# Where the lower key tiles' attention weights are formed: in the scores' PSUM bank by VectorE, as for the upper tiles

## The chip, the cores and the metric

The kernel runs on the 8 cores of one Trainium2 chip. Every core runs the same program on its own share of the queries, with no exchange between cores. The metric is the device time in microseconds of the slowest core. Each core has five engines with a queue of their own: TensorE (PE: matrix products and transposes, its weight loads shown apart as PEld), VectorE (DVE), ScalarE (ACT), GpSimd (POOL) and SyncE (SP, which here issues every DMA). Each works through its queue in order; semaphores order one engine against another.

## The reference

One layer of a hybrid decoder, 2048 tokens, width 1024. The input is normalised, projected, and goes through three parallel groups (a gated spatial unit, stick-breaking attention with 8 heads of 64, a pooling mixer); the heads are normalised, projected out and added to the input; a gated MLP with a short convolution follows, then a last norm. The change is in the stick-breaking attention, of which this is computed for one block of queries:

```python
z = jnp.einsum('bhtd,bhsd->bhts', qb, k).astype(jnp.float32) * (HEAD_DIM ** -0.5)
mask = (s_idx[None, :] < t_idx[:, None])[None, None]
log_1m = jnp.where(mask, jax.nn.log_sigmoid(-z), 0.0)
tail = lax.cumsum(log_1m, axis=3, reverse=True) - log_1m
log_a = jax.nn.log_sigmoid(z) + tail
att = jnp.where(mask, jnp.exp(log_a), 0.0)
out = jnp.einsum('bhts,bhsd->bhtd', att, v.astype(jnp.float32))
```

The weight of key s is sigmoid(z) at s times the product of sigmoid(-z) over all later keys before the query. The kernel calls sigmoid(z) the gate and the running product of sigmoid(-z), taken from the last key backwards, the keep.

## The kernel before

**Tiles and units.** A core owns two blocks of 128 queries: an early one (block 0) and a late one (block 1), each with two tokens of halo in front. The 2048 keys are swept from the end in 8 tiles T = 7 to 0 of 256 keys. Tiles 7 to 4 (HALF and up) concern only the late block, so one unit there is a pair of heads; tiles 3 to 0 concern both blocks, so one unit is one head with both blocks side by side. Each tile begins with a small unit for the halo tokens of all heads (32 rows). That makes 5 units in each upper and 9 in each lower tile, 56 in all. Unit n has a score bank `z[n % 2]` in PSUM (two banks) and a slot of `keep` and of `gate` in SBUF (a ring of 3).

**One unit, step by step.** PE multiplies queries and keys into z (`scores`, L1843 for heads and L1849 for the halo). ACT takes two sigmoids (`gates`). DVE runs the product backwards over the keys (`scan`, one scan per block: L1385, and L1383 for the late block of a lower tile), starting from the value that POOL carried over from the tile above (`bring_carry` L818, saved by L824). The gate and the shifted keep are multiplied (`weigh`). PE transposes the result into a `turned` bank (`turn`, L1862), ACT and DVE split it into a high and a low part (L1080 and L1402, `low_att`), PE multiplies with the values into the single bank `y_acc` (`multiply_v`, L1878 and L1881), and DVE adds that to the head's sum (`add_y`, L1429).

**The two ways to weigh.** `weighed_in_bank(n)` chooses between them. For the upper tiles ACT writes sigmoid(-z) to `keep` in SBUF first (L1064) and then turns the bank itself into sigmoid(z) (L1065); the scan runs in place in SBUF, and DVE multiplies the bank with the keep (L1396). For the lower tiles ACT writes sigmoid(z) to `gate` in SBUF first (L1069) and then turns the bank into sigmoid(-z) (L1070); the scan reads the bank and writes `keep`, and POOL multiplies `keep` and `gate` in SBUF (L830).

**What sets the order.** The order on each engine is written out by hand, one loop over n on each, with fixed lags: a unit is transposed two steps after its scores (TURN_LAG) and multiplied with the values four steps after (AV_LAG). Between the units stand the projections of keys and values for the tile two further down (L212 to L214 on `proj`, done by `project`; `scale_k` L1348, `low_k` L806 and `low_v` L1354 finish them, and SP moves the keys to their place, L637), the split of the inputs (POOL, `low_x` L780), and the token norms (`mean_tokens` L1332, `spread_rms` L1340). Tile 0 has no projections left beside it. In their place come the pooling mixer, the gated unit (`gate_a` L1570 and L1573 on DVE) and the first head norms: `sum_heads` (L2004, PE), `head_means` (L1542, DVE), `inverse_heads` (L878 and L879, POOL), `spread_heads` (L1551 and L1552, DVE) and `turn_heads` (L2025, PE). `low_o` (L1577, DVE) splits the output weights. The first `inverse_heads` stands behind the last unit's work in POOL's queue.

**Bank and slot reuse.** The scores of unit n wait, in the lower tiles, for the scan of unit n-2, because the scan is the last reader of the bank. The weighing is the last reader in the upper tiles, and there they wait for that.

Of the kernel before, what the change touches and what calls it, by code (L numbers as in the profile page):

```python
# [49 lines left out]
HALF = NT // 2  # L50
HALO_UNIT = ()
UNITS = [(T, heads) for T in range(NT - 1, -1, -1)
         for heads in [HALO_UNIT, *([(2 * p, 2 * p + 1) for p in range(NHB // 2)] if T >= HALF else [(h,) for h in range(NHB)])]]
# [118 lines left out]

def weighed_in_bank(n):

    return UNITS[n][0] >= HALF


def turn_step(X):
# [188 lines left out]
def build(nc, io):  # L367
    m = memory(nc)
    with ExitStack() as ctx:
# [388 lines left out]
        def _(pool):  # L758
# [61 lines left out]
            def weigh(n):  # L820

                r, w = rows(n), parts(n)
                pool.wait_ge(scan_done, n + 1)
                pool.tensor_copy(carry_of(n), m["keep"][0:r, n % RING, 0:w, 0]).then_inc(carried, 1)  # L824
                if weighed_in_bank(n):
                    return
                pool.wait_ge(gate_done, n + 1)
                pool.wait_ge(carry_in, n + 1)
                g = m["gate"][0:r, n % RING, 0:w]
                pool.tensor_tensor(g, m["keep"][0:r, n % RING, 0:w, 1:TW + 1], g, ALU.mult).then_inc(weighted, 1)  # L830
# [148 lines left out]
        def _(act):  # L979
# [71 lines left out]
            def gates(n):  # L1051

                r, w = rows(n), parts(n)
                act.wait_ge(scores_done, n + 1)
                if n == 0:

                    act.wait_ge(w_split, W_END)
                    act.wait_ge(q_moved, 32)
                zz = z[n % 2][0:r, 0:w * TW].rearrange("p (b t) -> p b t", b=w)
                if weighed_in_bank(n):  # L1060
                    if n >= RING:
                        act.wait_ge(weighted, n - RING + 1)
                        act.wait_ge(carried, n - RING + 1)
                    act.activation(m["keep"][0:r, n % RING, 0:w, 0:TW], zz, ACT.Sigmoid, scale=-1.0).then_inc(keep_done, 1)  # L1064
                    act.activation(zz, zz, ACT.Sigmoid).then_inc(gate_done, 1)  # L1065
                    return
                if n >= RING:
                    act.wait_ge(turned_done, n - RING + 1)
                act.activation(m["gate"][0:r, n % RING, 0:w], zz, ACT.Sigmoid).then_inc(gate_done, 1)  # L1069
                act.activation(zz, zz, ACT.Sigmoid, scale=-1.0).then_inc(keep_done, 1)  # L1070
# [225 lines left out]
        def _(dve):  # L1296
# [71 lines left out]
            def scan(n):  # L1368
                T, heads = UNITS[n]
                r, w = rows(n), parts(n)  # L1370
                if n == FIRST[T]:
                    dve.wait_ge(here_ready, NT - T)
                dve.wait_ge(keep_done, n + 1)
                dve.wait_ge(carry_in, n + 1)
                keep = m["keep"][0:r, n % RING]
                start = m["here"] if heads else m["halo_here"]
                if n >= RING:
                    dve.wait_ge(weighted, n - RING + 1)
                for x in range(w):
                    back, before = keep[:, x, 0:TW][:, ::-1], keep[:, x, TW:TW + 1]  # L1380
                    first = back if weighed_in_bank(n) else z[n % 2][0:r, x * TW:(x + 1) * TW][:, ::-1]
                    if heads and T < HALF and part_block(n, x) == 1:
                        s = dve.tensor_tensor_scan(back, first, back if weighed_in_bank(n) else start[:, ::-1], before, ALU.mult, ALU.bypass)  # L1383
                    else:
                        s = dve.tensor_tensor_scan(back, first, start[:, ::-1], before, ALU.mult, ALU.add)  # L1385
                s.then_inc(scan_done, 1)
# [871 lines left out]
```

## Time and profile before

| | |
|---|---|
| time, median of 3 runs | 597.33 us (597.17 to 598.8) |
| profiled execution | 597.11 us, its slowest core 5 with a span of 595.2 us |
| spans of the 8 cores | 589.1 to 595.2 us |
| busy on core 5 | PE 560.6 us (94%), DVE 394.7 (66%), ACT 316.1 (53%), POOL 296.7 (50%) |
| mean granted TensorE clock | 0.969 to 0.982 of full speed |
| upper tiles (7 to 4) on core 5 | about 76 to 207 us |
| lower tiles (3 to 0) on core 5 | about 207 to 352 us, tile 0 from 318 us |

The profile is of one execution on its slowest core. Busy time of an engine says how much of a stretch it worked, not what made the others wait; for that there are the waits, and the chain of work that ended last. The engines overlap their own consecutive instructions a little, so the distance from one start to the next (here called a slot) is often shorter than the printed duration. A line of the timeline gives start, duration, engine, source line, operation, and in brackets the idle time ahead of it with what ended it.

### The profile page before, as it was taken

Reading aid. Unit: us, or ns where it says so; the run is one execution under the profiler, and the core shown is the slowest. Engines: PE = TensorE matmul, PEld = TensorE weight load, DVE = VectorE, ACT = ScalarE, POOL = GpSimd, SP = SyncE. Lnnn points to the kernel's source line nnn. Section 1 sums busy time; section 2 is a strip of 40 time slices with the busy share of each in tenths; the row PEclk is TensorE's granted clock in tenths of the full one; section 3 lists DMA queues with packets and bytes.
Section 4 is the critical chain, followed back from the end, with each engine's and each line's share of the span. In section 5 each row is a group of like instructions: output and inputs, shape, how many; then the busy total and the mean of one; then the engine's idle time right before and its main releaser. Section 6 shows DMA issues by size and latency. Waiting matters only on the chain.

```text
span 595.1 us, 11186 instructions; the slowest of 8 cores (589.1 to 595.2 us)
## 1 busy us (share of the span) xinstructions
PE 560.6 (94%) x4164; PEld 531.2 (89%) x4164; DVE 394.7 (66%) x676; ACT 316.1 (53%) x594; POOL 296.7 (50%) x319
## 2 busy tenths in 40 slices
PE   5997899699999999999999999999999999999995
PEld 4997788598989979899998878989999999999994
DVE  3979726768476679856767886766667676664442
ACT  5584456354353555565454764545766766454330
POOL 5634147534141427547354567573987988600000
PEclk7998899799999999999999997998999999999997
DMA  8669563416152442415022323663776746035601
GB/s 240 194 203 251 151 212 99 123 54 148 49 115 98 94 121 71 111 51 120 6 59 50 144 72 106 206 196 95 255 236 222 248 163 229 39 97 196 191 5 72
DMA packets 34741, 80.20 MB, mean 135 GB/s; under 512 B 6528, under 2 KB 15104, under 8 KB 34560
## 3 DMA queue, kind: packets, MB, share of 16 engines
q1 hardware_dynamic: 34688, 79.49, 45.0%
q8 instruction: 34, 0.56, 0.4%
q14 instruction: 19, 0.16, 0.1%
HBM read 68.45 MB, written 1.05 MB: 117 GB/s over the span
## 4 chain that ended last, share of the span: by engine, by line
PE 60%; issue 9%; DMA 8%; POOL 7%; DVE 6%; ACT 5%; SPq 4%; POOLq 0%; DVEq 0%; ACTq 0%
PE proj L212 8%; PE proj L214 8%; PE proj L213 8%; PE turned L212 6%; PE turned L213 6%; PE turned L214 6%; DMA k_t<-k_tmp 4%; SPq L637 3%; PE z L212 3%; PE z L214 3%; PE z L213 3%; DMA x_tok<-in_x_tokens 3%; POOL gate L830 2%; PE z L1849 2%; POOL k_tmp L806 2%
## 5 line engine op out<-in xcount | busy, mean ns | idle before, releaser
L212 PE MATMUL proj<-x_hi,wk_hi 128*128 128x256 f32 x256 | 75.1, 294 | 4.4 <-DVE wk_lo L1308 3.4
L958 POOL TENSOR_TENSOR up_lo<-up_raw,up_hi 128x1024 fp32r<-128x1024 f32 x28 | 68.2, 2447 | 20.6 <-ACT up_hi L1223 20.4
L213 PE MATMUL proj<-x_lo,wk_hi 128*128 128x256 f32 x256 | 73.0, 285 | 0.0
L214 PE MATMUL proj<-x_hi,wk_lo 128*128 128x256 f32 x256 | 72.9, 285 | 0.0
L824 POOL COPY carry<-keep 128x2 f32<-128x2 f32 (+1 forms) x56 | 10.4, 186 | 108.8 <-DVE keep L1385 54.4
L212 PE MATMUL proj<-wv_hi,x_hi 128*128 128x512 f32 x128 | 53.4, 417 | 2.2 <-DVE wv_lo L1308 2.2
L212 PEld LDWEIGHTS proj<-x_hi,wk_hi 128*128 128x128 f32 x256 | 49.5, 193 | 5.3 <-DVE wk_lo L1308 3.7
L214 PE MATMUL proj<-wv_hi,x_lo 128*128 128x512 f32 x128 | 50.8, 397 | 0.0
L213 PE MATMUL proj<-wv_lo,x_hi 128*128 128x512 f32 x128 | 50.7, 396 | 0.0
L780 POOL TENSOR_TENSOR x_lo<-x_raw,x_hi 128x512 fp32r<-128x512 f32 x30 | 38.6, 1292 | 23.0 <-ACT x_hi L1010 23.0
L213 PEld LDWEIGHTS proj<-x_lo,wk_hi 128*128 128x128 f32 x256 | 49.6, 194 | 0.0
L213 PE MATMUL turned<-g_lo,wd_hi 128*128 128x256 f32 x176 | 49.5, 281 | 0.0
L214 PE MATMUL turned<-g_hi,wd_lo 128*128 128x256 f32 x176 | 49.5, 281 | 0.0
L212 PE MATMUL turned<-g_hi,wd_hi 128*128 128x256 f32 x176 | 49.5, 281 | 0.0
L214 PEld LDWEIGHTS proj<-x_hi,wk_lo 128*128 128x128 f32 x256 | 49.5, 193 | 0.0
L1402 DVE TENSOR_TENSOR att<-turned,att 128x512 fp32r<-128x512 f32 x48 | 32.3, 673 | 16.4 <-ACT att L1080 16.4
L830 POOL TENSOR_TENSOR gate<-keep,gate 128x512 f32<-128x512 f32 (+1 forms) x36 | 41.1, 1141 | 0.2 <-issue 0.2
L1069 ACT ACTIVATE gate<-z 128x512 f32<-128x512 f32 (+1 forms) x36 | 20.6, 571 | 38.8 <-PE z L1843 33.9
L806 POOL TENSOR_TENSOR k_tmp<-k_tmp 128x512 fp32r<-128x512 f32 x16 | 21.8, 1367 | 31.8 <-ACT k_tmp L1038 31.7
L212 PE MATMUL z<-x_hi,up_hi 128*128 128x260 f32 x128 | 36.6, 286 | 0.8 <-DVE x_lo L1669 0.8
L1724 DVE TENSOR_TENSOR wd_lo<-wd_raw,wd_hi 128x1408 fp32r<-128x1408 f32 x16 | 28.3, 1805 | 12.9 <-ACT wd_hi L1266 12.9
L213 PE MATMUL z<-x_lo,up_hi 128*128 128x260 f32 x128 | 36.1, 282 | 0.0
(314 smaller groups left out, 1930.3 us busy)
## 6 DMA issues: line engine op xcount, KB each, us to landing
up_raw<-in_w_up SPq DMA_DIRECT2D x30, 512.0 KB, 4.8
wd_raw<-in_w_down SPq DMA_DIRECT2D x16, 704.0 KB, 6.1
w_raw<-in_w_first SPq DMA_DIRECT2D x17, 512.0 KB, 7.3
k_t<-k_tmp SPq DMA_DIRECT2D x64, 128.0 KB, 2.4
x_raw<-in_x_tiles SPq DMA_DIRECT2D x28, 256.0 KB, 3.0
x_tok<-in_x_tokens SPq DMA_DIRECT2D x14, 512.0 KB, 3.8
up_raw_more<-in_w_up SPq DMA_DIRECT2D x14, 512.0 KB, 4.4
wo_raw<-in_w_o SPq DMA_DIRECT2D x8, 512.0 KB, 4.0
```

The costliest lines, as they stand in the source:

```text
L212: pe.matmul(out, sh, mh, start=first and i == 0, stop=False)
L213: pe.matmul(out, sh, ml, start=False, stop=False)
L214: mm = pe.matmul(out, sl, mh, start=False, stop=last and i == n - 1)
L637: sp.dma_start(dst, src).then_inc(k_moved, 16)
L780: pool.tensor_tensor(x_low(X)[:, ks, 0:w], x_raw(X, q), x_high(X)[:, ks, 0:w].bitcast(F32), ALU.subtract).then_inc(xlo_done, 1)
L806: pool.tensor_tensor(low.bitcast(F32R), low, k_parts(e)[:, 0], ALU.subtract).then_inc(k_split, 1)
L830: pool.tensor_tensor(g, m["keep"][0:r, n % RING, 0:w, 1:TW + 1], g, ALU.mult).then_inc(weighted, 1)
L958: pool.tensor_tensor(m["up_lo"][:, i % 4], up_raw(i).rearrange("p (k f) -> p k f", k=KD), m["up_hi"][:, i % 4].bitcast(F32), ALU.subtract) ...
L1069: act.activation(m["gate"][0:r, n % RING, 0:w], zz, ACT.Sigmoid).then_inc(gate_done, 1)
L1402: dve.tensor_tensor(att_columns(r, 1, own), turned[r % 2][:].rearrange("p (c t) -> p c t", t=P), att_columns(r, 0, own).bitcast(F32), ALU. ...
L1724: dve.tensor_tensor(m[f"wd_lo{dc % 2}"][:, fs], m["wd_raw"][:, dc % 2].rearrange("p (f d) -> p f d", f=NF)[:, fs], m[f"wd_hi{dc % 2}"][:, ...
L1849: mm = pe.matmul(zz[0:HALO_ROWS, 0:TW], q_halo(h, a), k_t[T % 2][:, h], start=h == a == 0, stop=h == NHB - 1 and a == 1)
```

## The change

`weighed_in_bank` answers True for every unit:

```diff
--- before.py
+++ after.py
@@ -172,7 +172,7 @@
 
 def weighed_in_bank(n):
 
-    return UNITS[n][0] >= HALF
+    return True
 
 
 def turn_step(X):
```

So the 36 units of the lower tiles take the other branch on four engines. ACT takes sigmoid(-z) first and into SBUF, sigmoid(z) second and in place. DVE scans in place in SBUF: the early block with `keep` and the query mark `here` as inputs, the late block with `keep` alone, and then multiplies bank and keep. POOL keeps only its two small copies for the carry. PE's instructions stand as before, but the scores of unit n wait for the weighing of unit n-2 and no longer for its scan.

VectorE's queue in tile 0, around its last scan (`wo_lo` is the split of the output weights, `y_stat` the head means). Before:

```order
L1577 TENSOR_TENSOR wo_lo<-wo_raw,wo_hi 128x1024
L1429 TENSOR_TENSOR y_sb<-y_sb,y_acc 128x260
L1385 SCALAR_TENSOR_TENSOR keep<-z,keep,here 128x256
L1383 SCALAR_TENSOR_TENSOR keep<-z,keep,here 128x256
L1402 TENSOR_TENSOR att<-turned,att 128x4x128
L1542 TENSOR_SCALAR y_stat<-misc 128x4 x2
```

VectorE's queue at the same place now:

```order
L1577 TENSOR_TENSOR wo_lo<-wo_raw,wo_hi 128x1024
L1429 TENSOR_TENSOR y_sb<-y_sb,y_acc 128x260
L1385 SCALAR_TENSOR_TENSOR keep<-keep,here 128x256
L1383 SCALAR_TENSOR_TENSOR keep<-keep 128x256
L1396 TENSOR_TENSOR gate<-z,keep 128x512
L1402 TENSOR_TENSOR att<-turned,att 128x4x128
L1542 TENSOR_SCALAR y_stat<-misc 128x4 x2
```

One instruction is added behind each pair of scans, ahead of the split of an earlier unit's weights, and the scans no longer read the bank z.

GpSimd's queue at the end of tile 0, from its third last unit to the first head norm (`y_stat`). Before:

```order
L824 COPY carry<-keep 128x2
L830 TENSOR_TENSOR gate<-keep,gate 128x512
L818 COPY keep<-carry 128x2
L824 COPY carry<-keep 128x2
L830 TENSOR_TENSOR gate<-keep,gate 128x512
L824 COPY carry<-keep 128x2
L830 TENSOR_TENSOR gate<-keep,gate 128x512
L878 TENSOR_TENSOR y_stat<-y_stat,minus_half 128x4 x2
```

GpSimd's queue at the same place now:

```order
L824 COPY carry<-keep 128x2
L818 COPY keep<-carry 128x2
L824 COPY carry<-keep 128x2 x2
L878 TENSOR_TENSOR y_stat<-y_stat,minus_half 128x4 x2
L879 TENSOR_TENSOR y_stat_halo<-y_stat_halo,minus_half 2x2x4
```

The multiplication is gone from GpSimd, so the head norm stands directly behind the copy of the last unit's carry.

## Rows read from the trace of the kernel before

**Rows 1.** Engines' busy time in four stretches of core 5: start:end, length, each engine's busy.
```profile
207.00:246.00 39.00, 38.40 (x276) 35.62 (x277) 31.53 (x60) 21.99 (x50) 20.77 (x32) 1.00 0.41 108
281.00:318.00 37.00, 37.00 (x270) 34.63 (x268) 24.96 (x43) 17.39 (x42) 17.50 (x31) 1.00 0.20 44
329.00:351.00 22.00, 20.00 (x166) 18.28 (x164) 21.39 (x42) 16.61 (x37) 13.30 (x22) 1.00 0.31 112
351.00:367.00 16.00, 15.68 (x78) 13.22 (x77) 9.95 (x27) 5.47 (x10) 12.11 (x10) 0.57 0.34 101
```

**Rows 2.** The chain that ended last, its end in tile 0.
```profile
346.73 1.14 POOL gate L830
347.87 2.34 POOL y_stat L878 x2
```

**Rows 3.** The costliest groups on the page, GpSimd's weighing.
```profile
L830 POOL TENSOR_TENSOR gate<-keep,gate 128x512 f32<-128x512 f32 (+1 forms) x36 | 41.1, 1141 | 0.2 <-issue 0.2
```

**Rows 4.** Timeline of tile 0, VectorE.
```profile
327.14 0.75 DVE L1354 SCALAR_TENSOR_TENSOR v_t<-proj,rcol,v_t 128x512 fp32r<-128x512 f32 x1 [1.31 <-ACT v_t L1048]
...
328.14 0.74 DVE L1385 TENSOR_TENSOR_SCAN keep<-z,keep,here 128x256 f32<-128x256 f32 x1
...
329.89 0.74 DVE L1385 TENSOR_TENSOR_SCAN keep<-z,keep,here 128x256 f32<-128x256 f32 x1
...
331.19 0.67 DVE L1402 TENSOR_TENSOR att<-turned,att 128x512 fp32r<-128x512 f32 x1
...
334.37 0.75 DVE L1385 TENSOR_TENSOR_SCAN keep<-z,keep,here 128x256 f32<-128x256 f32 x1 [0.22 <-ACT z L1070]
...
343.08 1.76 DVE L1577 TENSOR_TENSOR wo_lo<-wo_raw,wo_hi 128x1024 fp32r<-128x1024 f32 x1
...
345.10 0.74 DVE L1385 TENSOR_TENSOR_SCAN keep<-z,keep,here 128x256 f32<-128x256 f32 x1
...
348.13 1.20 DVE L1577 TENSOR_TENSOR wo_lo<-wo_raw,wo_hi 128x1024 fp32r<-128x1024 f32 x1
349.26 0.41 DVE L1429 TENSOR_TENSOR y_sb<-y_sb,y_acc 128x260 f32<-128x260 f32 x1
...
351.84 0.52 DVE L1551 COPY head_spread<-y_stat 128x256 f32<-128x256 f32 x2 [0.85 <-POOL y_stat_halo L879]
```

**Rows 5.** Timeline behind tile 0, TensorE.
```profile
349.82 0.71 PE L1881 MATMUL y_acc<-att,v_t 128*128 128x260 f32 x4 [0.91 <-DVE y_sb L1429]
...
352.74 0.44 PE L2025 MATMUL z<-ident,head_spread 128*128 128x128 f32 x2 [0.32 <-DVE head_spread_halo L1552]
```

**Rows 6.** Timeline of an upper tile, two units that are weighed on VectorE.
```profile
169.67 2.38 DVE L1385 TENSOR_TENSOR_SCAN keep<-keep,here 128x256 f32<-128x256 f32 x2
170.16 1.34 POOL L806 TENSOR_TENSOR k_tmp<-k_tmp 128x512 fp32r<-128x512 f32 x1 [3.63 <-ACT k_tmp L1038]
...
173.83 1.38 DVE L1385 TENSOR_TENSOR_SCAN keep<-keep,here 128x256 f32<-128x256 f32 x2
...
175.25 0.69 DVE L1396 TENSOR_TENSOR gate<-z,keep 128x512 f32<-128x512 f32 x1
...
175.85 1.06 DVE L1365 TENSOR_SCALAR here<-key_index,query_at 128x256 bf16<-128x256 bf16 x1
```

**Rows 7.** Timeline of tile 3, the second half of tile 2's keys.
```profile
232.24 0.76 DVE L1332 TENSOR_SCALAR meansq<-tok_mean 128x2 f32<-128x2 f32 x1
...
235.14 1.30 DVE L1340 COPY spread<-rcol 128x256 f32<-128x256 f32 x1
...
236.36 0.68 DVE L1348 TENSOR_TENSOR k_tmp<-proj,rstd_bc 128x512 f32<-128x512 f32 x1
...
239.10 2.51 SPq L637 DMA_DIRECT2D k_t<-k_tmp  x4
```

**Rows 8.** DMA issues on the page, and TensorE where tile 2 begins.
```profile
k_t<-k_tmp SPq DMA_DIRECT2D x64, 128.0 KB, 2.4
...
244.38 2.09 PE L1849 MATMUL z<-k_t,q_halo 128*32 128x256 f32 x16
```

## The prediction

> **What bounds the kernel now.** I read the table of stretches first, because the lower tiles are two different things [rows 1]. The columns are PE, PEld, DVE, ACT, POOL and then the granted clock. In tiles 3 to 1 PE is busy without a hole (37.00 of 37 us in tile 1, 38.40 of 39 in tile 3) while DVE has 25 to 31.5: PE's projections set the pace there. In tile 0, between 329 and 351 us, it is the other way round: DVE is busy 21.39 of 22 us and PE 20.00. Whatever the change puts on DVE has room in tiles 2 and 1, little in tile 3, and none in tile 0.
>
> Next the chain of waits. Through tile 0 it runs along POOL: at its end stand the last weighing, 1.14 us, and behind it the inverse root of the head means, 2.34 us [rows 2]. That looks as if POOL's weighing were on the path. It is the one view that must not be taken alone, since the chain follows an engine's queue where it finds no other cause. So I went to the timeline of DVE [rows 4]. It has the seven last units' scans between 328.14 and 345.10; I find one wait between 328.14 and 349.26, the 0.22 us at 334.37. POOL's 36 weighings cost 41.1 us in all [rows 3], but POOL finishes each inside the time that DVE needs for the rest of the unit.
>
> **The change part by part.** *ACT* takes the same two sigmoids of the same size in the other order. The scan may start one sigmoid earlier; where DVE never waits that is worth at most the 0.22 us at 334.37, and in tiles 3 to 1 it falls into time in which PE sets the pace. *POOL* loses 36 instructions. Nobody gains directly but the head norm at the end: DVE stood 0.85 us for POOL at 351.84 [rows 4]. *PE* waits with the scores of unit n for the weighing of unit n-2. In tiles 3 to 1 PE comes back to the same bank two units later, at 37 us for nine units some 8 us, so the wait is covered; in tile 0 PE follows DVE anyway.
>
> *DVE* gets 36 weighings, 32 of them of 128x512. The price of a unit can be read from the upper tiles, which already work so [rows 6]. An undisturbed pair of scans starts at 173.83, the weighing at 175.25, the next instruction at 175.85: 2.02 us. In tile 0 a pair of scans starts at 329.89 and the next instruction at 331.19: 1.30 us [rows 4]. The difference is 0.72 us a unit. From below it is 0.60, the weighing's slot alone, if the gap that the scan's end leaves ahead of it closes; from above 0.81, if the weighing's full 0.69 us counts. I take 0.72, which is measured in this form.
>
> *Tile 0.* DVE waits 1.31 us for ACT at 327.14, which swallows what is late before. From 328.14 on seven units add 7 x 0.72 = 5.04 us ahead of the addition at 349.26. Against it: the wait of 0.22 us goes, and the split at 343.08, which took 1.76 us beside a POOL weighing where its twin at 348.13 takes 1.20, gets 0.56 shorter. That leaves 4.26 us at 349.26. From there the path goes over PE: its product at 349.82 had waited for just this addition, and the head sums, one more product and the first turned head norm at 352.74 follow in PE's order [rows 5]. PE there waited 0.32 us for the spread norms, which depend on POOL; POOL's inverse root now starts right behind the last scan's carry, is ready before DVE gets to it, and that wait goes. So 4.26 - 0.32 = 3.94 us arrive at the turned head norm, behind which PE is busy 15.68 of 16 us [rows 1] and gives nothing back. Bounds: 7 x 0.60 less all reliefs and another 0.3 us from the gated unit's steps, 2.8; 7 x 0.81 less 0.22 and 0.32, 5.1.
>
> *Tile 3.* Here DVE must keep one appointment: the second half of tile 2's keys. DVE scales it at 236.36, SP issues its four moves from 239.10 for 2.51 us [rows 7]; the last, issued near 241.0, lands 2.4 us later, at 243.4, and PE wants it at 244.38 [rows 8]. About 0.95 us are to spare. Ahead of 236.36 the weighings of two units cannot hide (1.44 us; the earlier ones fall into DVE's waits).
>
> The scans also change their inputs from bank and mark to keep and mark, both in SBUF. The upper tiles show what that does beside POOL: the pair at 169.67 took 2.38 us and not 1.38, with POOL's subtraction at 170.16 running for 1.34 us; the second scan came only when POOL had ended [rows 6]. One such meeting, with the same subtraction for the first half of the keys, falls on a scan here: 1.0 us. What goes is the same kind of collision of the small steps at 232.24 and 235.14 (0.76 and 1.30 us beside POOL's work), some 1.2 us. Delay 1.44 + 1.0 - 1.2 = 1.25, less 0.95 to spare: PE loses about 0.3 us, which does not come back. Bounds 0 (no meeting) and 2.5 (two meetings, no relief: 1.44 + 2.0 - 0.95).
>
> The Trainium skill, in "SBUF — State Buffer", section "SBUF: two separate sides", says that a VectorE instruction with two SBUF inputs and a GpSimd one that reads SBUF take a shared port pair in turn, whole instructions at a time, so that one blocks. By that rule, with which the pair at 169.67 agrees, tile 3 costs the 0.3 us; if the scans met nothing there it would cost nothing. Tile 1 has such meetings too, but there DVE is idle for 12 us, of which nine weighings take 6.5; tile 2 I take as alike.
>
> *Sum.* 3.94 + 0.3 = 4.2 us on the profiled execution's span of 595.2, to which 1.9 us outside belong (597.11 us). The median of the runs is 0.22 us above that execution, so 597.33 + 4.2 = 601.5 us. With the bounds, 2.8 + 0 to 5.1 + 2.5: 600.1 to 604.9.
>
> **The rivals.** *POOL was the pace (faster).* The chain is right, and each unit of tile 0 is as long as POOL's weighing makes it. For it: the chain itself, and the 0.85 us that DVE waits for POOL. Then nine units gain 1.14 - 0.72 us [rows 3], 3.8 us: 593.5 us; or at the least the 0.85 us at the end, 596.5. It decides if DVE has 0.72 us of idle time per unit in tile 0; the stretch shows 0.6 us in 22. Against it: exactly that.
>
> *Hidden after all (no change).* DVE's 97% counts overlapping instructions, and PE with 20.00 of 22 is close behind; if the two take turns on the path, a weighing on DVE partly fills the time in which DVE would have stood for PE. I give it two of the seven units' weighings on the path, +1.2: 598.5 us. For it: PE's wait at 349.82 is only 0.91 us [rows 5]. Against: the timeline shows no wait of DVE for PE from 328.14 to 349.26.
>
> *The clock falls once more (slower still).* From 351 to 367 the granted clock is 0.57 of full speed, which as a mix of its two levels, 1.2 and 2.4 GHz, is some 13.8 of 16 us at the lower [rows 1]; ahead of it PE had begun to wait. The longer tile 0 has more such waits. A further stretch of that length takes 6.9 us of PE's work; the wider tile (22 + 5 us for 20 us of work) covers about half. +3.5 on top: 605 us. Against it: nothing in tile 0 shows a PE wait over 1 us.
>
> **How the numbers follow.** I give the forecast (601.5, its own range 600.1 to 604.9) 58%, the clock 14%, the hidden case 18%, POOL's pace 10%. About 0.3%, 1.8 us, is what a measurement of this kernel tells from no change; so 595.5 and 599.1 are the borders. Faster is nearly all of POOL's pace, 0.08; within the borders the hidden case and the weak end of POOL's, 0.18; slower the rest, 0.74. The range of 598.0 to 605.5 leaves out POOL's pace and the worst of the clock.
>
> **What would show it.** In the profile of the changed kernel: a slot of about 2.0 us from the scans' start to behind the weighing in tile 0, DVE without a hole from its start there, the turned head norm some 4 us later than 352.74; PE without holes through tiles 2 and 1; PE idle under 1 us at the start of tile 2; scan pairs of 2.4 us where POOL subtracts. Wrong would be: DVE idle in tile 0 (then POOL or PE set the pace), PE waiting for the weighing in tiles 3 to 1, or a new stretch at the lower clock before 350 us.

## The result, and the profile of the changed kernel

The changed kernel took 605.03 us in the median of four runs (601.78, 604.26, 605.8 and 613.34; in the last two cores ran slower at a lower clock, so it is left out of the ratio, and so are two such cores of one profile below, of which six are read). Against the kernel before, 597.33 us, the ratio is 1.0106 with a 95% interval of 1.0076 to 1.0136: slower by 6.3 us, 4.5 to 8.1. Run once more with the experiments it came out at 1.0102 (1.0059 to 1.0145).

GpSimd is freed as the diff says, and the kernel is slower all the same. On the page, the lines that answer to [rows 3]: GpSimd's weighing is gone, VectorE's has 56 instructions (36 more than before), and the scans now all read SBUF.

```profile
PE 559.0 (93%) x4164; PEld 529.5 (88%) x4164; DVE 411.4 (69%) x712; ACT 315.9 (53%) x594; POOL 256.7 (43%) x283
...
L1385 DVE TENSOR_TENSOR_SCAN keep<-keep,here 128x256 f32<-128x256 f32 x64 | 50.6, 812 | 2.2 <-POOL p_t L867 1.4
...
L1396 DVE TENSOR_TENSOR gate<-z,keep 128x512 f32<-128x512 f32 (+1 forms) x56 | 36.5, 652 | 1.9
```

The page is that of core 3, the slowest this time; the rows of before were those of core 5, so the comparison goes on core 5, whose stages lie some 2 us earlier than in the run before. The stretches that answer to [rows 1], same columns (start:end, length, PE, PEld, DVE, ACT, POOL, granted clock, DMA):

```profile
205.00:244.00 39.00, 38.51 (x277) 35.73 (x278) 35.45 (x67) 21.89 (x50) 12.19 (x24) 1.00 0.39 106
279.00:316.00 37.00, 37.00 (x270) 34.63 (x269) 29.55 (x52) 17.30 (x42) 7.99 (x22) 1.00 0.20 44
327.00:349.00 22.00, 17.93 (x144) 16.11 (x142) 21.60 (x44) 14.21 (x32) 3.15 (x14) 1.00 0.26 101
```

In tiles 3 and 1 VectorE takes 3.9 to 4.6 us more and PE is as full as before. In tile 0 VectorE was full and stays full, and PE falls from 20.00 to 17.93 of 22 us: here the time is lost. VectorE's timeline there, core 5, answering to [rows 4]:

```profile
325.04 0.75 DVE L1354 SCALAR_TENSOR_TENSOR v_t<-proj,rcol,v_t 128x512 fp32r<-128x512 f32 x1 [0.87 <-ACT v_t L1048]
...
331.17 0.74 DVE L1385 TENSOR_TENSOR_SCAN keep<-keep,here 128x256 f32<-128x256 f32 x1
331.82 0.73 DVE L1383 TENSOR_TENSOR_SCAN keep<-keep 128x256 f32<-128x256 f32 x1
332.58 0.69 DVE L1396 TENSOR_TENSOR gate<-z,keep 128x512 f32<-128x512 f32 x1
333.19 0.68 DVE L1402 TENSOR_TENSOR att<-turned,att 128x512 fp32r<-128x512 f32 x1
...
344.67 1.20 DVE L1577 TENSOR_TENSOR wo_lo<-wo_raw,wo_hi 128x1024 fp32r<-128x1024 f32 x1
...
349.90 1.20 DVE L1577 TENSOR_TENSOR wo_lo<-wo_raw,wo_hi 128x1024 fp32r<-128x1024 f32 x1
351.03 0.41 DVE L1429 TENSOR_TENSOR y_sb<-y_sb,y_acc 128x260 f32<-128x260 f32 x1
...
352.68 0.49 DVE L1551 COPY head_spread<-y_stat 128x256 f32<-128x256 f32 x2
```

The slot from the first scan to behind the weighing is 333.19 - 331.17 = 2.02 us. PE's timeline in the same tile, core 5, only the rows at which it waited, and the first of the turned head norms (to [rows 5]):

```profile
328.30 0.71 PE L1843 MATMUL z<-k_t,q_t 128*128 128x256 f32 x4 [0.88 <-DVE gate L1396]
...
330.80 0.71 PE L1843 MATMUL z<-k_t,q_t 128*128 128x256 f32 x4 [0.47 <-DVE gate L1396]
...
333.42 0.71 PE L1843 MATMUL z<-k_t,q_t 128*128 128x256 f32 x4 [0.94 <-DVE gate L1396]
...
344.88 1.46 PE L2004 MATMUL misc<-head_sel,y_sq 128*128 128x2 f32 x16 [1.58 <-DVE y_stat_halo L1543]
...
349.51 0.71 PE L1881 MATMUL y_acc<-att,v_t 128*128 128x260 f32 x4 [0.31 <-DVE y_sb L1429]
...
351.58 0.72 PE L1881 MATMUL y_acc<-att,v_t 128*128 128x260 f32 x4 [0.92 <-DVE y_sb L1429]
...
354.04 0.38 PE L2025 MATMUL z<-ident,head_spread 128*128 128x128 f32 x2
```

Every wait is for VectorE. With one of 0.22 us at 334.35 they come to 5.32 us. Before, TensorE waited 0.15, 0.82, 0.91 and 0.32 us in this tile, 2.20 in all, once for GpSimd's weighing:

```profile
331.20 0.66 PE L1862 MATMUL turned<-ident,gate 128*128 128x128 f32 x4 [0.82 <-POOL gate L830]
```

So that one wait for GpSimd is gone, and the waits have grown by 3.1 us in all. A ruler that hardly varies from run to run is the time from the start of a tile's halo scores on PE to that of the next tile's, and in tile 0 to the first turned head norm. In both profiles, and on every core but for single hits of up to 0.6 us, tile 2 takes 36.2 and tile 1 35.9 us. Tile 0 took 36.24 to 36.37 us on all eight cores before. Now it takes 39.67 and 39.69 on the two cores whose clock does not fall in it (1 and 5), and 40.7 to 42.7 on the other six. This "length of tile 0" is read in all experiments.

### The profile page after: what moved, and what is told of

The parts are those of the page before. It is cut to its first block, busy times and chain, and to the rows that moved or that the text cites. A ratio compares the mean times of both kernels' runs of the same rounds, so it can differ in the third digit from the quotient of the medians.

```text
span 600.0 us, 11186 instructions; the slowest of 8 cores (590.6 to 600.0 us)
## 1 busy us (share of the span) xinstructions
PE 559.0 (93%) x4164; PEld 529.5 (88%) x4164; DVE 411.4 (69%) x712; ACT 315.9 (53%) x594; POOL 256.7 (43%) x283
## 4 chain that ended last, share of the span: by engine, by line
PE 60%; DVE 9%; DMA 9%; issue 7%; ACT 6%; POOL 4%; SPq 4%; DVEq 0%; POOLq 0%; ACTq 0%
PE proj L212 8%; PE proj L214 8%; PE proj L213 8%; PE turned L212 5%; PE turned L213 5%; PE turned L214 5%; DMA k_t<-k_tmp 4%; SPq L637 3%; PE z L1849 3%; PE z L212 3%; DMA x_tok<-in_x_tokens 3%; PE z L213 3%; PE z L214 3%; PE turned L1862 2%; PE z L1843 2%
## 5 line engine op out<-in xcount | busy, mean ns | idle before, releaser
L1064 ACT ACTIVATE keep<-z 128x512 f32<-128x512 f32 (+1 forms) x56 | 31.6, 564 | 73.4 <-PE z L1843 55.6
L1385 DVE TENSOR_TENSOR_SCAN keep<-keep,here 128x256 f32<-128x256 f32 x64 | 50.6, 812 | 2.2 <-POOL p_t L867 1.4
L806 POOL TENSOR_TENSOR k_tmp<-k_tmp 128x512 fp32r<-128x512 f32 x16 | 23.0, 1442 | 39.1 <-ACT k_tmp L1038 39.0
L1396 DVE TENSOR_TENSOR gate<-z,keep 128x512 f32<-128x512 f32 (+1 forms) x56 | 36.5, 652 | 1.9
```

What stands on the lines that cost most here:

```text
L806: pool.tensor_tensor(low.bitcast(F32R), low, k_parts(e)[:, 0], ALU.subtract).then_inc(k_split, 1)
L1396: dve.tensor_tensor(m["gate"][0:r, n % RING, 0:w], zz, m["keep"][0:r, n % RING, 0:w, 1:TW + 1], ALU.mult).then_inc(weighted, 1)
```

## The experiments

The theory: VectorE's queue paces tile 0, so a weighing more per unit there is the whole loss. Rivals: the scans' new form, the bank that is held longer, the clock, or tiles 3 to 1. All times are compared with runs of the kernel before that were made beside them. The changed kernel again, the form alone, "splits later, mean early" and "before, splits later" ran at a mean granted clock of 0.92 to 0.94, at which the kernel before takes 611.55 us; there the ratio and the length of tile 0 are to be read.

| kernel | length of tile 0, us (cores) | time against before, 95% |
|---|---|---|
| before; again | 36.2 to 36.4 (16) | 1.0005 (0.9981 to 1.0030) |
| changed | 39.7 (2), 40.7 to 42.7 (6) | 1.0106 (1.0076 to 1.0136) |
| changed, again | 39.7 (4), 41.2 to 42.2 (4) | 1.0102 (1.0059 to 1.0145) |
| tiles 3 to 1 alone | 36.0 to 36.1 (8) | 1.0006 (0.9982 to 1.0030) |
| tile 0 alone | 39.7 (5), 40.7 to 42.1 (3) | 1.0076 (1.0050 to 1.0102) |
| last four units alone | 37.8 (2), 38.8 to 40.8 (6) | 1.0042 (1.0020 to 1.0064) |
| weighed twice | 46.2 to 46.4 (7), 47.6 | 1.0165 (1.0139 to 1.0190) |
| form of the scans alone | 38.1 to 38.2 (8) | 1.0027 (1.0007 to 1.0048) |
| outside the bank | 39.7 (3), 40.7 to 42.7 (3) | 1.0076 (1.0052 to 1.0099) |
| mean early | 39.6 to 39.7 (3), 41.0 to 41.3 (5) | 1.0069 (1.0046 to 1.0093) |
| both splits behind the tile | 39.1 (2), 42.1 to 42.7 (6) | 1.0173 (1.0150 to 1.0195) |
| splits later, mean early | 38.5 to 39.0 (8) | 1.0090 (1.0064 to 1.0116) |
| before, splits later | 35.8 (7), 36.5 | 1.0051 (1.0027 to 1.0074) |

**Where it is lost.** Three parts of the change by themselves.

```diff
 def weighed_in_bank(n):
-    return True
+    return UNITS[n][0] >= 1
```

> The change for tiles 3 to 1 alone (27 units); tile 0 stays with GpSimd's weighing. Theory (VectorE sets the pace in tile 0, and nowhere else in the lower tiles): no difference to the kernel before, 597.0 to 598.0 us; each core's stretch from tile 3's start to tile 0's first scores 109.1 to 109.5 us as before, tile 0 from its first scores to the turned head norm 36.3 us as before. Rival A (scans that read SBUF twice lose time to GpSimd's subtractions in tiles 3 to 1, or PE waits for the weighing there): half of the loss or more stays, 600 us or above. Rival B (the loss is one of the clock over the whole lower half, wherever the work is moved): also above 599, with a mean granted clock below that of the kernel before.

596.88 us, 1.0006 of before. 27 weighings more on VectorE and the scans' new form cost nothing there; both rivals fall. Tile 3, where 0.3 us were forecast, takes 37.0 to 37.1 us as before.

```diff
-    return True
+    return UNITS[n][0] >= HALF or UNITS[n][0] == 0
```

(VectorE's `weigh` also waits for the unit before where GpSimd weighed that.)

> The change for tile 0 alone (9 units; tiles 3 to 1 stay with GpSimd; VectorE's first weighing of tile 0 waits for GpSimd's last one). Theory (VectorE's pace in tile 0): the whole loss, as the changed kernel, 601 to 605 us, tile 0 from its first scores to the turned head norm 39.5 us on a core whose clock does not fall in it (36.3 before) and 40.5 to 42.5 where it does. Rival A (tiles 3 to 1 carry it): 598 to 600.

601.07 us, 1.0076; the length of tile 0 is 39.67 on five cores, to the hundredth that of the whole change. The loss is tile 0's.

```diff
-    return True
+    return UNITS[n][0] >= HALF or n >= NU - 4
```

(With the same wait for the unit before.)

> The last four units of tile 0 alone are weighed by VectorE. Theory (each unit costs VectorE's path the 0.6 us that a weighing occupies it, 0.72 by the forecast, and GpSimd, free sooner, gives back up to 0.85 at the head norm and 0.56 at the wo_lo split): 4 x 0.6 = 2.4 less 0.3 to 1.4, so +1.0 to +2.1 us on a core without a clock fall in the tile: 598.3 to 599.8. Rival C (a threshold: only once all units are VectorE's does PE follow it): within 0.5 us of the kernel before. Rival D (the loss is in the clock that falls in tile 0 after PE's waits): the same +3 or more as with all units if the clock falls as early, else nothing.

598.88 us, +2.5 by the ratio with an interval of 1.2 to 3.8, too wide to tell from the 1.0 to 2.1 expected. Tile 0 on the two cores without the lower clock is 37.8, +1.45, in the middle of that. No threshold: four units cost 1.45, nine 3.4. PE's waits of 1.64, 0.30 and 0.92 us (core 6) are those of the whole change; its three for the weighing are not there.

**What a weighing costs when nothing covers it.**

```diff
+                if UNITS[n][0] == 0:
+                    dve.tensor_tensor(gate(n), zz, keep(n), ALU.mult).then_inc(weighed_once, 1)
+                    dve.wait_ge(weighed_once, n - FIRST[0] + 1)
                 dve.tensor_tensor(gate(n), zz, keep(n), ALU.mult).then_inc(weighted, 1)
```

> The changed kernel with each weighing of tile 0 done twice on VectorE (the second waits for the first). Theory (VectorE is saturated in tile 0 and PE's slack is used up by the first weighing): the second costs its whole slot, 0.65 to 0.75 us for each of eight heads, so tile 0 from its first scores to the turned head norm goes from 39.67 to 44.5 to 45.7 us, against only 3.4 us that the first weighings cost. Rival (the first weighing's cost is mostly a changed wait of PE for the bank, not VectorE's time): 2 to 3.5 us more, 41.5 to 43.

606.23 us; tile 0 is 6.5 to 6.8 us longer on seven cores than with one weighing on a core without the lower clock, beyond the 4.8 to 6.0 expected. Here, though, the lower clock begins in the tile on all eight cores (granted clock over the tile 0.85 to 0.93), so not all of that is the weighing's. VectorE's timeline of core 7 has one unit's two weighings, and the two waits behind the last unit that came on top:

```profile
334.44 0.69 DVE L1398 TENSOR_TENSOR gate<-z,keep 128x512 f32<-128x512 f32 x1
335.17 0.69 DVE L1400 TENSOR_TENSOR gate<-z,keep 128x512 f32<-128x512 f32 x1
335.77 0.68 DVE L1406 TENSOR_TENSOR att<-turned,att 128x512 fp32r<-128x512 f32 x1
...
354.85 0.43 DVE L1433 TENSOR_TENSOR y_sb<-y_sb,y_acc 128x260 f32<-128x260 f32 x1 [0.33 <-PE y_acc L1885]
356.33 0.69 DVE L1406 TENSOR_TENSOR att<-turned,att 128x512 fp32r<-128x512 f32 x1 [1.06 <-ACT att L1081]
```

A second weighing is a slot of 0.73 us (334.44 to 335.17); seven on the path make 5.1, as the theory has it and half as much again as the 3.4 of the first ones. The other 1.4 on this core are the two waits, in a stretch in which PE had the lower clock (mean 0.79 from 344 to 360 us on this core). The reliefs that the first weighings found (below) are used up once.

**Is it the form, or the bank?** The change moves the scans into SBUF and holds the bank until the weighing. First the form by itself, with GpSimd weighing as before (operands shortened here and below):

```diff
+ act.activation(keep(n), zz, Sigmoid, scale=-1.0).then_inc(keep_done, 1)
  act.activation(gate(n), zz, Sigmoid).then_inc(gate_done, 1)
- act.activation(zz, zz, Sigmoid, scale=-1.0).then_inc(keep_done, 1)
  # the scans run in place in keep; scores(n) waits for gate_done of n - 2
```

> Of the change only the form of the scans: ScalarE writes sigmoid(-z) into keep in SBUF first and the gate into SBUF second, VectorE's scans run in place in SBUF, GpSimd still weighs. Theory L (a scan with both inputs in SBUF and a GpSimd operation on SBUF hold each other up for whole instructions; in tile 0 GpSimd weighs for 1.14 us beside each pair of scans): pairs of 2.0 to 2.5 us instead of 1.30 in tile 0, +0.7 to +1.1 us a unit there, so 601 to 605 us. Rival M (the form costs nothing, the weighing on VectorE is all of the loss): 596.5 to 597.5, pairs of 1.38 us.

613.08 us, 1.0027: theory L in kind, not in size. Tile 0 is 1.8 us longer on all eight cores, not 6. VectorE and GpSimd in tile 0 of this kernel, core 0:

```profile
328.73 0.74 DVE L1392 TENSOR_TENSOR_SCAN keep<-keep,here 128x256 f32<-128x256 f32 x1
328.83 1.62 POOL L835 TENSOR_TENSOR gate<-keep,gate 128x512 f32<-128x512 f32 x1 [0.21 <-issue]
...
329.39 1.60 DVE L1390 TENSOR_TENSOR_SCAN keep<-keep 128x256 f32<-128x256 f32 x1
...
331.20 1.19 POOL L835 TENSOR_TENSOR gate<-keep,gate 128x512 f32<-128x512 f32 x1
...
331.50 1.43 DVE L1392 TENSOR_TENSOR_SCAN keep<-keep,here 128x256 f32<-128x256 f32 x1
```

A scan that meets GpSimd's multiplication ends 0.54 us after that does (330.99 after 330.45, 332.93 after 332.39), as if it ran only when GpSimd is done. The same multiplication beside scans that read the bank, in the kernel before, left the pairs at 1.30 us. The Trainium skill, "SBUF — State Buffer", section "SBUF: two separate sides", says that a VectorE operation with two SBUF inputs and a GpSimd one that reads SBUF exclude each other for whole instructions; the trace agrees. Only four of the units' pairs meet it, for 0.4 to 0.9 us each: elsewhere in the tile VectorE has other work when GpSimd starts. The change itself pays none of this in tile 0, since it takes GpSimd's work away with it.

Then the bank: as the change, but in tiles 3 to 0 ScalarE writes both sigmoids to SBUF, and PE may overwrite the bank once the second is done.

```diff
- act.activation(zz, zz, ACT.Sigmoid).then_inc(gate_done, 1)
+ act.activation(gate(n), zz, ACT.Sigmoid).then_inc(gate_done, 1)
- dve.tensor_tensor(gate(n), zz, keep(n), ALU.mult).then_inc(weighted, 1)
+ dve.tensor_tensor(gate(n), gate(n), keep(n), ALU.mult).then_inc(weighted, 1)
- pe.wait_ge(weighted, n - 1)
+ pe.wait_ge(gate_done, n - 1)
```

> The changed kernel with the gate outside the bank in tiles 3 to 0: ScalarE writes both sigmoids to SBUF, VectorE scans and weighs there as in the changed kernel, and PE's scores wait only for the second sigmoid of the unit two before, not for its weighing. Theory (VectorE's time paces tile 0): PE's three waits for the weighing (0.88, 0.47 and 0.94 us) turn into waits for other things that VectorE delivers late; tile 0 from its first scores to the turned head norm 39.0 to 39.7 us and the time as the changed kernel's. Rival (the bank that is now held until the weighing is what costs): tile 0 37.4 to 38.2 us and 1.5 to 2.3 us off the changed kernel's time.

601.72 us, 1.0076; tile 0 39.65 to 39.70 on three of the six cores, as in the changed kernel. The rival falls. (The time holds 1 us of tile 3 besides, which takes 38.0 to 38.2 us here; the section on the prediction comes back to it.) PE's waits on core 7 have changed their names and not their sum: 0.54 + 0.90 + 1.40 = 2.84 us where the bank gave 0.88 + 0.47 + 0.94 + 0.22 = 2.51.

```profile
336.43 0.63 PE L1873 MATMUL turned<-ident,gate 128*128 128x128 f32 x4 [0.54 <-DVE att_halo L1416]
...
339.30 0.74 PE L1892 MATMUL y_acc<-att,v_t 128*128 128x260 f32 x4 [0.90 <-DVE att L1413]
...
342.36 0.72 PE L1892 MATMUL y_acc<-att,v_t 128*128 128x260 f32 x4 [1.40 <-DVE y_sb L1440]
```

**Can PE's largest wait be taken away?** The 1.58 us for the first mean of the head sums:

```diff
+                if last_step(n) == 7:
+                    head_means(0)
                 if n < NU:
                     scan(n)
...
-                if step in (7, 8):
-                    head_means(step - 7)
+                if step == 8:
+                    head_means(1)
```

> The changed kernel with one small step moved: VectorE forms the first mean of the head sums ahead of the seventh head's scan instead of behind its weighing. Theory (1.58 us of PE's new waiting in tile 0 is for this step, which merely stands behind the longer unit): tile 0 from its first scores to the turned head norm 38.5 us (39.67 with the change, 36.3 before), nothing lost behind it; the time 1 us below the changed kernel, +0.5 to +0.9% of the kernel before. Rival (VectorE's queue as a whole is late, so PE only waits elsewhere): 39.3 to 39.7 us.

601.09 us, 1.0069; tile 0 39.64 to 39.66. My theory here was wrong and the rival right: the 1.58 us are gone, and PE waits for VectorE two rows further on instead (core 7; 0.76 + 1.12 + 0.91 where there were 1.58 + 0.31 + 0.92).

```profile
349.27 0.72 PE L1883 MATMUL y_acc<-att,v_t 128*128 128x260 f32 x4 [0.76 <-DVE y_sb L1429]
...
352.44 0.72 PE L1883 MATMUL y_acc<-att,v_t 128*128 128x260 f32 x4 [1.12 <-DVE y_sb L1429]
...
354.50 0.71 PE L1883 MATMUL y_acc<-att,v_t 128*128 128x260 f32 x4 [0.91 <-DVE y_sb L1429]
```

**Can VectorE be relieved?** Its two splits of the output weights stand in tile 0's queue with 1.13 us each. In all three tries they were moved; in the second with the early mean, in the third on the kernel before.

```diff
-                if step in (7, 9):
-                    low_o((step - 7) // 2)
                 if step == 11:
                     spread_heads(0)
+                    low_o(0)        # first try; second and third: low_o(0) at step 9,
+                    low_o(1)        # low_o(1) at step 12 behind head_means(2)
```

> The changed kernel, with VectorE's first two splits of the output weights (wo_lo, 1.13 us each in its queue) moved out of tile 0 to behind the first spread of the head norms. Theory (VectorE's queue is the path through tile 0): the turned head norm comes 2.2 us earlier than in the changed kernel (39.5 to 37.3 us behind the first scores where the clock does not fall), and the time falls by about 2, to 601 to 603 us, unless PE later stands for the split weights, which the profile would show as PE waiting for wo_lo. Rival E (PE and its wait for y_acc set the pace, VectorE only looks full): no change against the changed kernel, 603 to 605.

> The changed kernel with three of VectorE's small steps in tile 0 placed elsewhere: the first mean of the head sums ahead of the seventh head's scan instead of behind its weighing, the first split of the output weights two units later, the second behind the last unit. Theory (where VectorE is late it holds PE up at three places: 1.58 us for the mean, 0.31 and 0.92 us behind the splits): these waits go, tile 0 from its first scores to the turned head norm 37.0 to 37.7 us (39.7 with the change where the clock does not fall, 36.3 before), the time some 2 us below the changed kernel. Rival (as with both splits behind the last unit, the output weights come late and PE stands for them later): no gain or worse, with a wait of PE of 1 us or more for y_lo or wo_lo between 355 and 375 us.

> The kernel before with the two splits of the output weights placed as in the run above (the first two units later, the second behind the last unit). Theory (PE is only just behind VectorE in tile 0 of the kernel before: it waits there 0.91 us behind the second split and 0.32 for the spread norms, and has no other wait from 331 us on): at most 1.2 us gained, 595.6 to 596.6. Rival (VectorE's queue is the only path): 2.3 to 2.9 us gained, 594 to 595. Rival (the weights come late): 597 or above.

606.51 us (1.0173), 616.51 (1.0090), 614.22 (1.0051). The first two were expected to gain 2 us on the changed kernel and did not: the first is slower than it, the second (1.0090 against 1.0102) cannot be told from it. The third was to gain up to 1.2 on the kernel before and lost. Tile 0 does shorten: 39.67 to 39.1, to 38.5, and 36.3 to 35.8. The second try is the clearest. One split, 1.13 us, has left the tile there (the other only moved within it), and against the early mean alone, 39.65, 1.1 us of it arrive: VectorE's queue is the path. In the first both have left, 2.26 us, and 0.6 arrive, because others are close behind: VectorE then stands twice for ScalarE, 0.74 us each (core 0), and TensorE still 1.61 us for the mean. In the third some 1.7 us of VectorE's time have left (the split beside GpSimd was the longer one) and 0.5 arrive.

Behind tile 0 all that is gone again, by the rival of lateness: on core 0 PE stands 2.32, 3.07 and 2.92 us for the low part of the head outputs. In the third (core 0, SP, ScalarE and PE; VectorE's late split starts at 353.03):

```profile
354.26 8.01 SPq L716 DMA_DIRECT2D wo_raw<-in_w_o  x3
...
357.45 1.06 ACT L1159 ACTIVATE wo_hi<-wo_raw 128x1024 fp32r<-128x1024 f32 x1 [3.74 <-DMA wo_raw<-in_w_o]
...
358.68 0.90 ACT L1164 ACTIVATE y_hi<-y_t,g_mix 128x260 fp32r<-128x260 f32 x2
...
359.86 0.36 PE L212 MATMUL z<-y_hi,wo_hi 128*128 128x260 f32 x1 [2.92 <-DVE y_lo L1562]
```

The split frees one of two buffers of raw weights; only then, at 354.26, does SP ask for the next piece. Late, ScalarE stands for that DMA, the head outputs' high part stands behind it in ScalarE's queue, VectorE's low part behind that, and PE 2.92 us behind all of them. What looked like filler has an appointment through SP's queue. The experiments gave no version that beats the kernel before.

**How much is chance.** The changed kernel and the kernel before once more, without an edit.

> The changed kernel once more, beside the others on one chip. Theory (the loss is tile 0's alone, as with the change in tile 0 alone): the same as that one within the error, +0.5 to +1.0% of the kernel before. Rival (tiles 3 to 1 add to it): +1.1% or more, with PE idle in tiles 3 to 1 on most cores.

618.21 us, 1.0102, between the theory's 1.0 and the rival's 1.1%. Tiles 3 to 1 take 37.0 to 37.1, 36.1 to 36.2 and 35.9 to 36.2 us on all cores, so they add nothing here either.

> The kernel before against itself, with a second profile of all eight cores. It shows what a ratio of no change looks like (0.997 to 1.003 expected) and how far the cores of one execution lie apart. Theory (the change's part of every core's time is tile 0's 3.4 us, or more where the lower clock falls into the tile; the rest of the measured 4.5 to 6 us is that the slowest of eight cores is drawn from a wider spread): tile 0 within 0.3 us of 36.3 on all cores, no lower clock in it, 231 to 236 us behind it, slowest core 2 to 4 us above the mean. Rival (the stretch behind tile 0 is shorter in the changed kernel for a reason of its own): 233 us or more behind it on all cores.

597.37 us, 1.0005. In this second profile of before, tile 0 is 36.26 to 36.32 on all cores, 230.4 to 235.8 us follow from its end to the start of PE's last product (231.0 to 236.5 in the first), and the slowest core is 4.4 us above the mean (2.6 in the first, 4.8 in the changed kernel's). The rival falls with 230.4. Against the expectation, the lower clock does begin in tile 0 on two cores (granted clock 0.98 over the tile), as on two in the first profile, in its last 1.5 us. That the spread of the cores is wider after the change is not shown by this.

## Why the prediction was right, and where its terms were off

**Place and direction: right.** Tile 0, VectorE without a hole (21.60 of 22 us), nothing in tiles 2 and 1, slot 2.02 us as forecast to the hundredth, no wait left for GpSimd's inverse root (the spread at 352.68 shows none). What ScalarE's other order does by itself, no run shows. PE's new wait for the weighing of unit n-2 is covered in tiles 3 to 1; in tile 0 it shows with 0.88, 0.47 and 0.94 us and costs nothing by itself, since outside the bank tile 0 is as long. The change in tile 0 alone repeats the loss, in tiles 3 to 1 alone it is nothing.

**The tile 0 term, 3.94: measured 3.40 on core 5 and 3.4 on every core whose clock stays up.** Counted from the start of the value split, which comes 10.69 us behind the halo scores in both, the addition behind the second wo_lo split came at 349.26 - 327.14 = 22.12 us before and at 351.03 - 325.04 = 25.99 now: +3.87 where 4.26 was forecast. The seven slots came as forecast; what was too short is the list of reliefs. It had the wo_lo split beside GpSimd's weighing (1.76 to 1.20, which came as forecast) and missed its smaller like, in the timeline of VectorE before:

```profile
339.03 0.72 DVE L1573 TENSOR_TENSOR y_t<-s_b,u 128x260 f32<-128x260 f32 x1
...
340.30 0.43 DVE L1573 TENSOR_TENSOR y_t<-s_b,u 128x260 f32<-128x260 f32 x1
```

The first of the two gate products has both inputs in SBUF and ran beside GpSimd's weighing; it now takes 0.43 like its twin, 0.29 us less; the rest is a gap of 0.1 us ahead of the scan at 336.69 that closed. From the addition to the head norm the relief was 0.47 and not 0.32 (3.48 us before, 3.01 now).

**The tile 3 term, 0.3: measured 0.** The second half of tile 2's keys is scaled 7.26 us ahead of PE's halo scores on core 5, 8.02 before: 0.76 us late, within the 0.95 to spare. The forecast of 1.25 had a scan held up by GpSimd's subtraction for the first half, ahead of the scaling. That meeting came, but the scan was first and GpSimd gave way (its subtraction at 227.91 took 1.64 us, 1.29 before). The one that held VectorE up came with the second half, behind the scaling, and made there the pair of 2.4 us that was to be seen. Core 5, all engines:

```profile
235.03 0.68 DVE L1348 TENSOR_TENSOR k_tmp<-proj,rstd_bc 128x512 f32<-128x512 f32 x1
...
236.45 1.34 POOL L806 TENSOR_TENSOR k_tmp<-k_tmp 128x512 fp32r<-128x512 f32 x1 [1.49 <-ACT k_tmp L1038]
...
236.62 1.71 DVE L1383 TENSOR_TENSOR_SCAN keep<-keep 128x256 f32<-128x256 f32 x1
...
242.29 2.09 PE L1849 MATMUL z<-k_t,q_halo 128*32 128x256 f32 x16
```

The appointment itself is real, and the changed kernel keeps it narrowly. Outside the bank the weighing has both inputs in SBUF, one of them meets the subtraction for the first half and takes 1.60 us instead of 0.69, and then PE stands for the keys, 0.44 to 0.59 us on the six cores, and tile 3 is 1 us longer. Core 7:

```profile
235.44 1.60 DVE L1407 TENSOR_TENSOR gate<-gate,keep 128x512 f32<-128x512 f32 x1
...
250.30 2.06 PE L1860 MATMUL z<-k_t,q_halo 128*32 128x256 f32 x16 [0.55 <-DMA k_t<-k_tmp]
```

There PE starts 7.15 to 7.28 us behind the scaling, hardly less than the 7.26 of the changed kernel. With the form of the scans alone, PE waits up to 0.20 us there and tile 3 takes 37.4 to 37.5. So the wait that was forecast is one that can come, and the changed kernel just escapes it.

**The rivals.** *POOL was the pace* is refuted: without GpSimd's weighing tile 0 is longer, unit for unit. *Hidden after all* has a true part: seven units of 0.72 us, 5.04 in all, cost 3.4 us and not more because waits, collisions and the head norm gave way, 1.64 us where the forecast had 1.10; the second weighings found nothing to give way and cost their 5.1 in full. *The clock* has a true part too, and tile 0 is longer than 39.7 us where it shows. Granted clock from the halo scores to the head norm and for 20 us behind it (the column ahead of the last two), before on core 5:

```profile
316.45:352.74 36.29, 33.84 (x257) 30.36 (x256) 32.15 (x63) 23.47 (x54) 18.96 (x32) 1.00 0.25 88
352.74:372.74 20.00, 20.00 (x110) 17.43 (x110) 11.62 (x31) 7.33 (x12) 12.96 (x10) 0.66 0.26 79
```

and in the changed kernel on core 1 and then on core 6:

```profile
315.46:355.13 39.67, 34.25 (x257) 30.45 (x256) 36.54 (x72) 23.66 (x54) 9.09 (x24) 1.00 0.22 80
355.13:375.13 20.00, 20.00 (x158) 18.08 (x157) 15.37 (x39) 10.48 (x18) 12.67 (x8) 1.00 0.41 129
...
315.23:357.91 42.68, 37.88 (x258) 33.65 (x256) 36.69 (x72) 24.47 (x55) 10.60 (x24) 0.91 0.21 75
357.91:377.91 20.00, 20.00 (x123) 17.11 (x123) 12.72 (x34) 7.20 (x14) 12.09 (x7) 0.77 0.26 80
```

Taken as a mix of the two levels, 1.2 and 2.4 GHz, core 5 before spent 20 x 0.34 / 0.5 = 13.6 us at the lower one, all behind the tile; core 6 after 7.7 us in it and 9.2 behind; core 1 none. Over the eight cores it is not more of it, as the rival had it, but earlier: the lower clock now begins inside the longer tile on six cores, where it began there on two before, in the last 1.5 us (granted clock 0.98). With this one of the prediction's own signs of being wrong came, a stretch at the lower clock before 350 us: on cores 0, 2 and 6 it begins between 346.7 and 349.7 (on core 6 the granted clock is 1.00 from 315.23 to 346.60 and 0.61 from 346 to 349). In the mean of the eight cores PE lost 0.2 us of work to it in tile 0 and 3.7 in the 20 us behind before; 1.5 and 1.2 now (the complement of the clock times the length, summed over the rows of each core). So part is given back: from the end of tile 0 to PE's last product the cores took 231.4 us in the mean, 233.3 and 232.9 in the two profiles before. The mean core is slower by 2.6 us in these profiles, the slowest of eight by 4.8. The slowest after, core 3, also lost 2.44 us in an upper tile, PE standing for keys from the DMA at 148 us; the kernel with tiles 3 to 1 alone had the same on its core 4, so it is no part of the change.

**The time.** 4.2 us were forecast. Tile 0 alone measured 4.5 (3.0 to 6.1), the whole change 6.3 (4.5 to 8.1). The mechanism gives 3.4 of it, and the spans of the single cores, which are kept for every run, show that this arrives: against the runs beside them the mean of the eight cores grew by 0.1 us with tiles 3 to 1 alone, 1.5 with the last four units, 3.0 with tile 0 alone, 4.0 with the changed kernel again and 9.8 with the second weighings (standard errors 0.3 to 0.7); tile 0 grew by 0, 1.45, 3.4, 3.4 and some 10. The rest is the distance of the slowest core from that mean. In runs of the kernel before it is 3.9 to 4.7 us on average; in those of the changed kernel 6.2 (three runs) and 6.7 (five), but with tile 0 alone, the mean early, the second weighings or outside the bank 3.8 to 5.2. Whether these 2 us belong to the change is open. The sum had no term for them, and both of its terms were too large: that the measured time still lies in the range is partly luck.

Why the lower clock begins inside the tile on some cores and behind it on others stays open: the core without any stretch at the lower clock had the same instructions as the others. With two weighings, where PE waits longer still, all eight cores have it inside the tile.

## What to carry to other kernels

Where an engine is full in one stage and idle in the others, ask of each moved instruction in which stage it lands: 27 of 36 cost nothing here, if narrowly, and nine cost everything. The price is a slot on the full engine less the collisions that leave with it; look for all operations with the same two inputs beside the engine that is freed, the small ones too. And an instruction on a full queue is not filler because nobody near it waits: the split that frees a DMA buffer (353.03 in the third try) had its reader 7 us and four queues further on.

## What the runs showed of the hardware that was not expected

The length of a tile repeats to some hundredths of a us over cores and runs, at a mean clock of 0.93 as of 0.98 (39.66 to 39.69 us on the eleven cores without the lower clock in it, of the changed kernel in two profiles and of tile 0 alone; 36.0 to 36.4 on the 24 cores of before in two profiles and of tiles 3 to 1 alone), while whole runs of one kernel differ by 5 us; a stage measured from landmark to landmark settles what the time cannot. GpSimd pays in the collision too, when a scan is there first: with the form of the scans alone its multiplication took up to 1.62 us for 1.19, and its copy of the carried column up to 0.59 for 0.19.
